# Filler products around the first mixes, a projection piece ahead of the last transposes, and two maps' low parts on VectorE

**Profiler page.** How to read it: one execution, slowest core, us unless ns; L and a number is a source line. 1 busy time by engine, 2 the same in 40 slices (tenths; PEclk the granted TensorE clock), 3 DMA queues, 4 the chain that set the end, 5 groups by cost and what they waited for, 6 DMA issues and landing times.

```text
span 1085.5 us, 15760 instructions; the slowest of 8 cores (1080.1 to 1085.5 us)
## 1 busy us (share of the span) xinstructions
PE 1075.6 (99%) x6222; PEld 947.8 (87%) x6222; DVE 769.4 (71%) x996; ACT 473.8 (44%) x719; POOL 317.4 (29%) x343
## 2 busy tenths in 40 slices
PE   9999999999999999999999999999999999999997
PEld 8998888888888888888888888898889999999996
DVE  4799999888898898878956868983453402435366
ACT  4864454434344443435543347661216211124365
POOL 3459357466374454110010004110004100301120
PEclk7999999999999999999999999999999999999999
DMA  8431356555544646438858875853238625999892
GB/s 250 175 117 40 108 140 155 141 149 142 131 136 120 175 99 154 128 79 251 242 167 257 245 230 180 261 203 114 94 112 265 214 78 179 333 332 321 288 290 81
DMA packets 69163, 194.74 MB, mean 179 GB/s; under 512 B 8129, under 2 KB 10001, under 8 KB 69090
## 3 DMA queue, kind: packets, MB, share of 16 engines
q1 hardware_dynamic: 50386, 138.51, 40.3%
q0 software_dynamic: 18560, 55.09, 18.8%
q10 hardware_dynamic: 144, 0.13, 0.0%
HBM read 160.68 MB, written 40.89 MB: 186 GB/s over the span
## 4 chain that ended last, share of the span: by engine, by line
PE 93%; DVE 4%; ACT 2%; DMA 1%; issue 0%; SPq 0%; DVEq 0%; ACTq 0%
PE ps L1073 24%; PE ps L1074 24%; PE ps L1075 24%; PE ps L1369 16%; PE ps L1411 1%; DVE ring_lo L2002 1%; PE ps L1139 1%; PE ps L1111 1%; DMA x_p<-in_x 1%; ACT junk L1593 1%; PE ps L1144 0%; DVE y_stp L2018 0%; PE ps L1514 0%; DVE y_st L2018 0%; DVE y_st L2013 0%
## 5 line engine op out<-in xcount | busy, mean ns | idle before, releaser
L1073 PE MATMUL ps<-a_hi,w_hi 128*128 128x512 f32 (+1 forms) x416 | 149.6, 360 | 0.1
L1075 PE MATMUL ps<-a_hi,w_lo 128*128 128x512 f32 (+1 forms) x416 | 148.3, 356 | 0.0
L1074 PE MATMUL ps<-a_lo,w_hi 128*128 128x512 f32 (+1 forms) x416 | 148.2, 356 | 0.0
L1073 PE MATMUL ps<-ring_hi 128*128 128x512 f32 x308 | 120.2, 390 | 0.2 <-DVE ring_lo L2002 0.2
L1074 PE MATMUL ps<-ring_lo,ring_hi 128*128 128x512 f32 x308 | 119.8, 389 | 0.0
L1075 PE MATMUL ps<-ring_hi,ring_lo 128*128 128x512 f32 x308 | 119.8, 389 | 0.0
L2144 DVE SCALAR_TENSOR_TENSOR conv<-u_t,cols,conv 128x1023 f32<-128x1023 f32 x80 | 107.2, 1340 | 17.8 <-ACT conv L1686 16.2
L1073 PE MATMUL ps<-t_hi,sum_hi 128*128 128x512 f32 x240 | 93.4, 389 | 0.0
L1074 PE MATMUL ps<-t_lo,sum_hi 128*128 128x512 f32 x240 | 93.4, 389 | 0.0
L1075 PE MATMUL ps<-t_hi,sum_lo 128*128 128x512 f32 x240 | 93.4, 389 | 0.0
L1073 PEld LDWEIGHTS ps<-a_hi,w_hi 128*128 128x128 f32 x416 | 78.6, 189 | 11.5 <-issue 0.3
(11 more groups left out here) (343 smaller groups left out, 2564.9 us busy)
## 6 DMA issues: line engine op xcount, KB each, us to landing
w_raw<-in_weights SPq DMA_DIRECT2D x94, 512.0 KB, 4.8
raw_more<-in_weights SPq DMA_DIRECT2D x48, 512.0 KB, 8.8
w_own<-in_weights SPq DMA_DIRECT2D x32, 512.0 KB, 7.9
sum_scratch<-conv POOLq DMA_DIRECT2D x52, 256.0 KB, 5.0
w_raw<-in_weights SPq DMA_DIRECT2D x44, 256.0 KB, 4.2
w_raw<-sum_scratch SPq DMA_DIRECT2D x42, 256.0 KB, 4.0
w_raw<-g_scratch SPq DMA_DIRECT2D x32, 256.0 KB, 3.4
g_scratch<-conv POOLq DMA_DIRECT2D x11, 512.0 KB, 5.5
```

Of the source, the lines that this page charges most:

```text
L1073: mm(dst, lhs[0], rhs[0], start=start, stop=False, skip_group_check=more)
L1074: mm(dst, lhs[0], rhs[1], start=False, stop=False, skip_group_check=more)
L1075: return mm(dst, lhs[1], rhs[0], start=False, stop=stop, skip_group_check=more)
```

**Starting point.**

| what | value |
|---|---|
| time, median of 3 runs | 1086.24 us (1085.73 to 1107.34) |
| the profiled execution's own time | 1087.27 us |
| its span, slowest core (core 0) | 1085.5 us |
| spans of cores 0 to 7 | 1085.5, 1081.0, 1082.5, 1080.1, 1080.5, 1083.0, 1082.2, 1081.9 us |
| TensorE busy | 1075.6 us, 99% |
| VectorE, ScalarE, GpSimd busy | 769.4 (71%), 473.8 (44%), 317.4 us (29%) |
| chain that ended last | TensorE 93%, VectorE 4%, ScalarE 2%, transfers 1% |
| granted clock in the first fortieth of the span | 0.7 of full speed, later 0.9 or more |

**Reference program.**

```python
def pool_mixer(h, w_groups, scale):
    for g, win in enumerate(POOL_WINDOWS):            # 2, 4, 8, 16
        ...
        parts.append((c - c_shift) / count - hf[..., lo:hi])
    diff = jnp.concatenate(parts, axis=-1).reshape(b, s, POOL_GROUPS, POOL_GROUP_DIM)
    y = jnp.einsum('bsgc,gcd->bsgd', diff, w_groups.astype(jnp.float32)).reshape(b, s, d)
    return (y * scale.astype(jnp.float32)).astype(h.dtype)

def reference(...):
    for layer in range(DEPTH):
        h = rms_norm(x, gains[0])
        m = pool_mixer(...) if layer % N_MIXERS == 0 else retention(...)
        x = x + rms_norm(m, gains[1])
        h = rms_norm(x, gains[2])
        f = conv_glu(h, mlp_w_up[layer], mlp_conv_w[layer], mlp_conv_b[layer], mlp_w_down[layer])
        x = x + rms_norm(f, gains[3])
    return x
```

**Change tried.**

- The scale row's tile has 128 partitions that VectorE sets to zero; the row is loaded into its first partition behind tile 1 and after that clearing, and the spread's products contract over 128 partitions.
- Filler products: 9 in place of 11 ahead of the spread, 5 ahead of mix 0, 6 ahead of mix 1.
- The scaled table of the tile before is made last, and has a count of its own in the semaphore that mixes wait for.
- The low parts of maps 2 and 3 are made by VectorE, not GpSimd.
- One begin piece stands ahead of the turn of tile 7; the order of the four pieces behind it is otherwise kept.
- In the last norm the first half's sum goes into the bias of ScalarE's square root; VectorE's addition of the halves is gone.

```diff
-        scale_row = place("scale_row", [1, d], F32, "G", 21 * TILE)
+        scale_rows = place("scale_rows", [P, d], F32, "G", 21 * TILE)
...
-            sp.dma_start(scale_row[:, :], first_row(pool_scale)).then_inc(rows_in[0], 16)
             load_tile(1)
+            sp.wait_ge(rows_cleared, 1)
+            sp.dma_start(scale_rows[0:1, :], first_row(pool_scale)).then_inc(rows_in[0], 16)
...
-            for g in range(G):
+            for g in range(G // 2):
                 ks = slice(g * GC, (g + 1) * GC)
                 pool.wait_ge(pw_hi_done, g + 1)
                 tt(pw_lo[:, ks, :], pw_raw[:, ks, :], f32(pw_hi[:, ks, :]), ALU.subtract).then_inc(pw_split, 1)
...
-            FIRST_IDLE, X2_IDLE = 11, 4
+            FIRST_IDLE, MIX_IDLE, X2_IDLE = 9, (5, 6), 4
...
             def pool_mix(t):
-                pe.wait_ge(mix_scaled, t + 1)
+                pe.wait_ge(mix_scaled, tables_scaled(t))
...
                 if 0 < t < EDGE_FIRST:
+                    pe.wait_ge(mix_scaled, tables_scaled(t) + 1)
...
-                    last = mm(ps[:, bank + n, :], ones[0:1, :], row[:, n * HALF:(n + 1) * HALF], start=True, stop=True)
+                    last = mm(ps[:, bank + n, :], ones[:, :], row[:, n * HALF:(n + 1) * HALF], start=True, stop=True)
...
             pe.wait_ge(rows_in[0], 16)
-            spread(scale_row, SCALE_BANK)
+            spread(scale_rows, SCALE_BANK)
+            keep_busy(MIX_IDLE[0], 5)
             pool_mix(0)
+            keep_busy(MIX_IDLE[1], 3)
             pool_mix(1)
...
                 if m == TT + 2:
                     begin(0, 0, 1, 1)
+                    begin(0, 0, 0, 2)
...
-            for q in (2, 3):
-                for r in range(2):
-                    begin(0, 0, r, q)
+            begin(0, 0, 1, 2)
+            for r in range(2):
+                begin(0, 0, r, 3)
...
-            act.wait_ge(last_summed, 1)
-            run(stat[:, 0, 2:3], stat[:, 0, 2:3], ACT.Sqrt, scale=1.0 / d, bias=stat[:, 0, 7:8]).then_inc(last_root, 1)
+                act.wait_ge(last_squared, n + 1)
+                if n == 0:
+                    chain.mark(run(stat[:, 0, 4:5], stat[:, 0, 0:1], ACT.Identity, scale=1.0 / d, bias=stat[:, 0, 7:8]))
+            chain.wait()
+            run(stat[:, 0, 2:3], stat[:, 0, 1:2], ACT.Sqrt, scale=1.0 / d, bias=stat[:, 0, 4:5]).then_inc(last_root, 1)
...
+            dve.memset(scale_rows[:, :], 0.0).then_inc(rows_cleared, 1)
...
-                if t < EDGE_FIRST:
-                    dve.tensor_scalar(before_mix[:, t - 1, :], before_m, stat[:, t - 1, 2:3], None, ALU.mult)
...
+                if t < EDGE_FIRST:
+                    dve.tensor_scalar(before_mix[:, t - 1, :], before_m, stat[:, t - 1, 2:3], None,
+                                      ALU.mult).then_inc(mix_scaled, 1)
...
             pool_low(1)
+            dve.wait_ge(pw_split, G // 2)
+            for g in range(G // 2, G):
+                ks = slice(g * GC, (g + 1) * GC)
+                dve.wait_ge(pw_hi_done, g + 1)
+                tt(pw_lo[:, ks, :], pw_raw[:, ks, :], f32(pw_hi[:, ks, :]), ALU.subtract).then_inc(pw_split, 1)
...
-                if n == 1:
-                    tt(stat[:, 0, 2:3], stat[:, 0, 0:1], stat[:, 0, 1:2], ALU.add).then_inc(last_summed, 1)
```

More of the change, by code:

```diff
@@ L464, in hybrid_trunk @@
             "edge_in edge_root edge_scaled edge_mixed edge_done")
-        small_in, gain_pre_in = sems("small_in gain_pre_in")
+        small_in, gain_pre_in, rows_cleared = sems("small_in gain_pre_in rows_cleared")
         gain_in, eps_done, cols_in, rows_spread = sems("gain_in eps_done cols_in rows_spread")
@@ L495, in hybrid_trunk @@
         last_root, out_ready, out_done = sems("last_root out_ready out_done")
-        half_ended, last_squared, last_summed = sems("half_ended last_squared last_summed")
+        half_ended, last_squared = sems("half_ended last_squared")
         act_chain, dve_chain, pool_chain = sems("act_chain dve_chain pool_chain")
@@ L521, in hybrid_trunk, with tables_scaled @@
         HALVED_ROOTS = 2
+        def tables_scaled(t):
+            return t + 1 + max(0, min(t, EDGE_FIRST) - 1)
         def half_root(t):
@@ L871, in _ @@
                 pool.dma_start(x_scr[t], x_p[:, t, :]).then_inc(x_stored[t // TH], 16)
-            pool.wait_ge(mix_scaled, TH)
+            pool.wait_ge(mix_scaled, tables_scaled(TH - 1))
             pool.wait_ge(edge_mixed, 1)
```

**Predicted.** TensorE, busy for 99% of the span, was taken as the bound. Core 0 minus 1.8 us and the others plus 1 to 4 gave 1084.5 us span, 1085.2 us time; 8 in 10 between 1081.5 and 1089.5.

**Outcome.** About level: a run takes 0.35% more time than it did.

The changed kernel takes 1089.71 us (median of 8 runs, 1088.2 to 1090.9) beside 1085.72 us for the kernel before: a ratio of 1.0035, 95% interval 1.0024 to 1.0045. It is 4.0 us slower by the medians. In the profiled execution the time is 1089.6 us for a slowest span of 1087.7, 1.9 us more; before, the profiled execution took 1087.27 us for a span of 1085.5, 1.8 us more.

The account below looks back on a forecast made before the run.

Parts of the forecast that it names:

- The row lands late: Kernel start: scale row lands behind tile 1, spread starts near 8.9 us, takes 2.0; first projections near 19.2 us.
- The fillers: Between the mixes: eleven filler products, 22 instructions, hold the clock and take about 2.7 us at full-clock rate.
- The clock: Start of core 0: loses 1.0 us, gets back about 2.2 by leaving half clock for the 4 us that followed.
- The step that failed: Sum over cores: core 0 minus 1.8 us, others plus 1 to 4, together near 1084.5 span and 1085.2 time.
- The begin piece: Tile 7's turn: moved piece fills 0.79 us of TensorE idling, but its low part is waited for; 0.1 us counted.
- The low parts on VectorE: Low parts of two maps made on VectorE: 0.3 us gained.
- The last norm: End of the kernel: the shorter last norm gains 0.2 us.
- The rival: Start: TensorE idles from near 5 us, clock falls on most cores, fillers paid at half clock; 1090 us, no separate chance.

**Why the prediction was wrong.**

The forecast was 1085.2 us, in effect no change, in a range up to 1089.5; the kernel took 1089.71, 0.35% slower.

The main cause of the slowdown is the place of the scale row's load: issued behind tile 1, the row comes late, and TensorE, which takes all its work in one fixed order, waits for it. The spread of the row started at 6.2 to 8.4 us on the eight cores after waits of 0.85 to 3.25 us, where it had started at 5.4 to 6.1 before. In the kernel before, this move alone made it 1.0017 times as long (1.0007 to 1.0027). In the changed kernel, putting the load back ahead of tile 1 took the ratio from 1.0035 to 1.0010 and the first projection from a mean of 18.5 to 15.3 us: 2.0 us by the earlier spread and 1.3 us because spread and first fillers then ran faster. The fillers at the mixes are the second half of it: they stand behind the late row, and leaving them out alone, with the row still late, took the ratio to 0.9999. With either edit alone the kernel can no longer be told from the one before. The moved projection piece is a third and smaller cause, 1.1 us on the way to the first 512-column product.

The Trainium skill, in DMA: Bandwidth & Descriptors, section Queues, rings and completion order, says that on each engine descriptors are taken in ring order, but that completion is not in the order of issue. The trace fits both: the row came later behind tile 1 though it was issued at the same moment (2.18 and 2.17 us on core 3), and yet on all eight cores it was there before tile 1, on core 3 at 7.75 us, with tile 1's first use at 8.59:

```profile
7.75 2.41 PE L1189 MATMUL ps<-scale_rows,ones 128*128 128x512 f32 x4 [2.42 <-DMA scale_rows<-in_pool_scale]
...
8.59 0.63 ACT L1643 ACTIVATE junk<-x_p 128x512 bf16<-128x512 f32 x1 [1.79 <-DMA x_p<-in_x]
```

Step by step:

- **The row lands late.** The prediction had the row land after tile 1, the spread start at 8.9 us and the first projection at 19.2. Measured were 7.4 and 18.5 as means, 20.7 on the latest core. That a late row delays everything was right. That the size came near is partly luck, two errors against each other: the row did not wait for all of tile 1, and the spread, reckoned at 2.0 us, took 3.1 by the mean, 1.98 on two cores and up to 3.78 on the others.
- **The fillers.** Their price, 2.7 us, was right in size for full clock (1.28 and 1.50 us measured). Without them, with the row late, the projections started 1.9 us earlier. With the row early the start was 15.3 us either way in one execution of each, because TensorE without fillers waits for the table of tile 1 until about 10.9 us; fillers fill most of that wait and cost the rest, 0.9 us at mix 1. A filler is free only inside a wait, and the late row had moved TensorE past that wait.
- **The clock.** It was to give core 0 about 2.2 us for 1.0 lost, and it did better there (first projection at 17.7 for 18.1, span 1.7 us shorter). But before, only some cores lost clock at the start; a core like number 3, at full clock then, had nothing to get back and began its projections at 19.0 us instead of 14.2.
- **The step that failed** is the last one of the sum, which took 1.8 us off core 0, put 1 to 4 us on the others, and let the cores meet near 1084.5 us of span and 1085.2 us of time. The terms were near (core 0 lost 1.7, the others came out between 0.5 under and 5.5 over), but the cores did not meet. They lay between 1080.1 and 1085.5 us before and between 1082.0 and 1087.7 after, as far apart as ever; the whole field moved up, by 2.4 us in the mean core span (1082.7 to 1085.1), and the slowest with it. The prediction's own 4 us on the core that stood at 1083.0 would have given 1087.0. Core 0 had been last by chance: in 47 executions of the kernel before each core was last in some, core 0 in ten. A second term of that step was short as well: from span to time it counted 0.7 us, and within one execution it is 1.8 before and 1.9 after. So of the 4.4 us between 1085.2 and the profiled 1089.6, 3.2 are the span and 1.2 this term.
- **The begin piece** (the 24 products moved ahead of tile 7's transposes) was counted as 0.1 us gained: a wait of 0.79 filled, and most of it lost again on tile 7's low part. That wait came, 0.71. Missed was a second, 1.25 us, for the low part of the next weight slice. VectorE and TensorE of core 6 in the changed kernel:

```profile
84.45 0.69 DVE L2040 TENSOR_TENSOR t_f<-ps,a_hi 128x512 f32<-128x512 f32 x1 [1.89 <-ACT a_hi L1618]
...
85.66 1.22 DVE L2042 TENSOR_TENSOR a_lo<-ps,a_hi 128x1024 fp32r<-128x1024 f32 x1
86.79 1.61 DVE L2203 TENSOR_TENSOR sum_f<-w_raw 128x512 f32<-128x512 f32 x1
...
90.13 1.68 DVE L2215 TENSOR_TENSOR sum_f<-sum_f,w_raw 128x512 f32<-128x512 f32 x1
91.73 2.31 DVE L1964 TENSOR_TENSOR w_lo<-w_raw,w_hi 128x1024 fp32r<-128x1024 f32 x1
```

```profile
86.93 0.38 PE L1078 MATMUL ps<-a_hi,w_hi 128*128 128x256 f32 x1 [0.71 <-DVE a_lo L2042]
...
94.19 0.47 PE L1078 MATMUL ps<-a_hi,w_hi 128*128 128x512 f32 x1 [1.25 <-DVE w_lo L1964]
```

  VectorE has idled 1.89 us for the turn, which is now later, and then works without a gap until 94.0 us; the slice's low part is last in that row. Before, on core 0, it idled 1.89 us just ahead of the slice's low part instead, so that it had slack where TensorE needed it. With the piece put back alone, the way to the first 512-column product is 63.4 us again instead of 64.5: the piece costs 1.1 us.
- **The low parts on VectorE.** 0.3 us was forecast; the 0.27 us wait for GpSimd is gone, and the way from the first projection to the edge products is 0.7 us shorter. The rest of that 0.7 goes with TensorE coming later to inputs that lie ready: with the row early and no fillers the same way is 10.0 us, only 0.2 under before. This was read from the ways and not tested by itself.
- **The last norm.** 0.2 us was forecast. From the last square's start to the last multiplication it was 1.59 us on core 0 before (1079.79 to 1081.38) and is 1.52 now:

```profile
1082.09 0.60 ACT L1945 ACTIVATE sq_last<-ps 128x512 bf16<-128x512 f32 x1 [0.39 <-PE ps L1080]
...
1082.81 0.29 ACT L1951 ACTIVATE stat<-stat 128x1 f32<-128x1 f32 x1
1082.81 0.69 DVE L2613 TENSOR_TENSOR y_tok<-ps,gain_last 128x512 f32<-128x512 f32 x1 [0.64 <-ACT sq_last L1945]
1083.42 0.15 DVE L2616 RECIPROCAL stat<-stat 128x1 f32<-128x1 f32 x1
1083.61 1.54 DVE L2620 SCALAR_TENSOR_TENSOR y_tok<-y_tok,stat,x_tok 128x512 f32<-128x512 f32 x3
```

  The root is ready at 1083.10, but VectorE is in its own product until about 1083.4, and the reciprocal stands behind that. The hop between engines was not the last thing that ended. Read from one core of each kernel, not tested by itself.
- **The rival** of the prediction, TensorE idle from 5 us until the row lands, the clock falling on most cores just there and all fillers paid at half clock, was priced at 1090 us, close to what was measured, and came true in part. TensorE was idle as it said. Three of eight cores (1, 3 and 7) had a granted clock of 0.57 to 0.65 from 8 to 12 us, and the spread was slow on six (2.4 to 3.8 us for 1.98), on three of them (0, 5 and 6) at a recorded clock of 1.00. The first fillers took 2.3 us instead of 1.28 on three cores, the second group 1.50 us on all. The sum of the forecast had no term for this pace.

**What to carry to other kernels.**

A small transfer that the in-order engine needs first is to be issued ahead of the large ones on the same queue: 4 KB behind 512 KB, moved alone, made the kernel before 1.8 us longer. Fillers are cheap only where the engine would wait anyway; moving another input later turns them into work on the path, so fill and load order have to be judged together. And ahead of moving a piece across a wait, follow the engine that the wait was for: what matters is whether it keeps its slack, and on eight cores the sum is made for each core: a gain of the one that was last before shortens the time only if no other core loses.

**What the runs showed of the hardware.**

The spread's products of 512 columns took 1.06 us each on cores 0 and 6 of the changed kernel and 0.59 on core 2, all at a granted clock of 1.00 in that stretch, and 1.06 already on one core of the kernel before, where the row filled one partition. Four of them took 3.78 us there, and 3.78 us as well on core 0 of the kernel before with the row behind tile 1, at a recorded 0.50 (1.2 of 2.4 GHz). So here the recorded clock does not tell the pace of the first products: at 1.00 some ran at the pace of half clock. That the record missed a fall is a guess, not shown. The Trainium skill, in TensorE: Matmul & The Clock Gate, section Seeing it yourself, warns that the clock's trace events have been observed to be unreliable, which would fit; no run here tests it.

The idle time ahead of the spread did not decide the recorded clock: core 1 idled 3.25 us and fell to 0.50 between 8 and 10 us, core 5 idled 3.09 us and stayed at 1.00. It goes with the pace better: in the four kernels with the row behind tile 1, all 18 cores that had idled 2.4 us or more took 2.4 to 3.8 us for the spread, and of the 14 that had idled less, nine took 1.98.
